# A PEER decoder layer on one core: 32 dots to a routing round, and one-hots made for four tokens at once

## The chip, the cores and the metric

The kernel runs on one core of a Trainium2 chip. The metric is the device time of one execution in microseconds (us). Three executions of the kernel before took 3110.98, 3111.89 and 3114.01 us; their median is 3111.89.

## The reference

The layer has a sequence of 1024 tokens, a model width of 1024, and all data in float32. A first half (convolution, gated mixing, an output projection) gives `x`. The second half, which the change concerns, is a mixer with retrieved experts:

```python
def peer_ffn(h, w_q, sub_keys, expert_u, expert_v):      # h: (1024 tokens, 1024)
    q = (hf @ w_q).reshape(T, PEER_HEADS, 2, D_HALF)     # 8 heads, two halves of 128
    s = jnp.einsum('thid,hind->thin', q, sub_keys)       # 128 keys for each half
    sv, si = lax.top_k(s, TOPK)                          # the best 16 of each half
    cand = (sv[:, :, 0, :, None] + sv[:, :, 1, None, :]).reshape(T, PEER_HEADS, TOPK * TOPK)
    cidx = (si[:, :, 0, :, None] * N_KEYS + si[:, :, 1, None, :]).reshape(...)
    top_s, pos = lax.top_k(cand, TOPK)                   # the best 16 pairs: 16 of 16384 experts
    eidx = jnp.take_along_axis(cidx, pos, axis=-1)
    gates = jax.nn.softmax(top_s)
    ...
        act = gelu(einsum('thkd,td->thk', expert_u[eb], hb)) * gb    # 128 dots of length 1024 per token
        return einsum('thk,thkd->td', act, expert_v[eb])             # and 128 weighted rows
```

The result is scaled, added to `x` and normalised.

## The kernel before

The 1024 tokens are 8 blocks of 128. After the first half the program goes through three stages, each a block of instructions for all engines with a barrier at its end.

**Routing** (`routing_block`). Block 0 is routed ahead; then come seven rounds, one for each of the blocks 1 to 7. In a round PE computes the queries and scores of a block in two groups of four heads (`query`), VectorE (DVE) finds the best keys (`choose_keys`), the best pairs (`choose_pairs`), turns positions into expert numbers (`decode`) and makes the gates (`gate`), and normalises and modulates the next block's `h` (`modulate`).

Between these pieces the experts of blocks 0 and 1 are already worked off. That work is cut into 16 units of one head, `n` = 0 to 15, eight for each block. `QuarterGather` lays a block's 128 tokens out as 32 tokens by four quarters of their experts, so that a unit is 16 gathers of 128 rows (512 KB each) from `expert_u`, 16 dots over 128x1024, and 16 gathers from `expert_v` which PE adds up into `y_ps`. There are 16 slots of 128x1024 (`Ring`, L904 and on). A slot's way is: an indirect DMA of U rows issued by GpSimd (POOL, L926), a dot by DVE that writes over the slot (L934), an indirect DMA of V rows into the same slot, and a `combine` on PE (L1078), which multiplies the slot with a diagonal of weights; then the slot is free for the next unit's U. The weights go from DVE's dots through a gelu (L1047) on ScalarE (ACT) and `weigh` (L1054) on DVE to `diagonal` (L1067) on ACT. POOL issues in a fixed order: 16 U of a unit, 16 V of it, then the next unit; a U waits for its slot's combine, a V for its dot.

Half a unit, eight dots, is a section. A round holds `PER_ROUND` = 3 sections, so 21 sections, ten units and a half, lie in the rounds. When unit 8 begins, the tokens are those of block 1: `load_h` brings their `h` in four DMAs (L1018), which must wait for the last dot of unit 7, and the sum `y_ps` of block 0 is copied and stored (L1291, L1219).

**The table** (`table_block`). Blocks 5 to 7 (384 tokens) are not gathered. For each of their tokens two one-hot matrices are made on DVE, `hot1` (the pair's first key, times its gate, L1721) and `hot2` (its second key, L1723); PE multiplies them (L1693) to a 128x128 table of gates over all experts. Four tokens, a quad, share a PSUM buffer of two, which ACT copies out (L1655); 24 quads make a part, which is stored in DRAM by one DMA of 6 MB (L1617). `by_pair`, from which the one-hots are made, comes through PE and ACT (L1645) after the routing. The remaining units (the second half of unit 10, and 11 to 15) are interleaved with the 96 quads by the list `QUADS`: so many quads behind each unit's dots. `COMBINE_AFTER` says after which of these quads PE combines four slots of the unit.

**Dense** (`dense_block`). PE runs all experts over blocks 5 to 7; DVE works off the gathered experts of blocks 2 to 4 beside it. A final block adds, normalises and stores.

## Time and profile before

| | |
|---|---|
| profiled execution | 3107.41 us, its span 3105.7 us |
| median of three executions | 3111.89 us |
| PE busy | 2494.0 us, 80% of the span |
| DVE busy | 2298.1 us, 74% |
| POOL busy | 1826.9 us, 59% |
| ACT busy | 616.1 us, 20% |
| DMA moved | 948.47 MB, 305 GB/s over the span |
| the seven routing rounds | about 687 to 1275 us |
| table stage with its tail | about 1275 to 1626 us |
| dense stage | about 1626 to 3085 us |

The shares of the span are averages over stages with different limits, so what a change in one stage is worth is read from that stage. Busy time counts work, not issuing or waiting. A wait for several things is put down to the one that came last.

### The profile page before, as it was taken

Reading aid. Unit: us, or ns where it says so; the run is one execution under the profiler, and the core shown is the slowest. Engines: PE = TensorE matmul, PEld = TensorE weight load, DVE = VectorE, ACT = ScalarE, POOL = GpSimd, SP = SyncE. Lnnn points to the kernel's source line nnn. Section 1 sums busy time; section 2 is a strip of 40 time slices with the busy share of each in tenths; the row PEclk is TensorE's granted clock in tenths of the full one; section 3 lists DMA queues with packets and bytes.
Section 4 is the critical chain, followed back from the end, with each engine's and each line's share of the span. In section 5 each row is a group of like instructions: output and inputs, shape, how many; then the busy total and the mean of one; then the engine's idle time right before and its main releaser. Section 6 shows DMA issues by size and latency. Waiting matters only on the chain. (4 is left out here: it accounts for less than half of the span.)

```text
span 3105.7 us, 36276 instructions
## 1 busy us (share of the span) xinstructions
PE 2494.0 (80%) x10823; PEld 1488.2 (48%) x10823; DVE 2298.1 (74%) x5560; ACT 616.1 (20%) x1137; POOL 1826.9 (59%) x1831
## 2 busy tenths in 40 slices
PE   6778987584666656456529999999999999999994
PEld 1545654383454434234315555555555555555552
DVE  0488998359889989899927677677667667776766
ACT  1212221212122222234311111111111111111113
POOL 0447767006666757676737666666656666666661
PEclk9889998797788778678759999999999999999997
DMA  9510003128898989899999999999999999999993
GB/s 333 210 55 0 0 0 149 61 55 295 337 349 296 367 293 361 306 382 413 385 367 367 376 400 410 374 410 368 410 371 411 409 370 410 370 410 367 410 409 146
DMA packets 286727, 948.47 MB, mean 305 GB/s; under 512 B 29742, under 2 KB 67170, under 8 KB 283033
## 3 DMA queue, kind: packets, MB, share of 16 engines
q0 software_dynamic: 184320, 671.17, 55.7%
q1 hardware_dynamic: 102296, 275.94, 23.3%
q8 instruction: 55, 0.90, 0.1%
q14 instruction: 56, 0.45, 0.0%
HBM read 904.25 MB, written 42.75 MB: 305 GB/s over the span
## 5 line engine op out<-in xcount | busy, mean ns | idle before, releaser
L926 POOL DMA_INDIRECT slots<-in_expert_v,wanted x640 | 797.3, 1246 | 329.5 <-issue 175.0
L926 POOL DMA_INDIRECT slots<-in_expert_u,wanted x640 | 693.2, 1083 | 488.7 <-issue 186.2
L934 DVE CUSTOM_DVE_ANT_0 slots<-slots,h 128x1024 f32<-128x1024 f32 x640 | 749.3, 1223 | 68.8 <-DMA slots<-in_expert_u,wanted 50.0
L1892 PE MATMUL s_dense_ps<-early,uT 128*128 128x384 f32 x2048 | 683.3, 487 | 0.0
L1901 PE MATMUL y_dense_ps<-early,coef_dense 128*128 128x512 f32 x1536 | 680.6, 592 | 1.5 <-DVE coef_dense L1956 1.5
L969 DVE SCALAR_TENSOR_TENSOR y_all<-slots,coef_d,y_all 128x1024 f32<-128x1024 f32 x384 | 495.3, 1290 | 29.9 <-DVE coef_dense L1956 13.3
L1892 PEld LDWEIGHTS s_dense_ps<-early,uT 128*128 128x128 f32 x2048 | 380.1, 191 | 238.7 <-issue 2.0
L1901 PEld LDWEIGHTS y_dense_ps<-early,coef_dense 128*128 128x128 f32 x1536 | 281.9, 190 | 308.9 <-issue 306.1
L1078 PE MATMUL y_ps<-slots,diag 128*32 128x512 f32 x1024 | 167.0, 789 | 186.0 <-DMA slots<-in_expert_v,wanted 158.9
L1850 ACT COPY uT<-uT_ps 128x512 f32<-128x512 f32 x256 | 149.3, 583 | 674.4 <-PE uT_ps L1884 674.4
L1956 DVE TENSOR_TENSOR coef_dense<-act_sb,g_tile 128x384 f32<-128x384 f32 x128 | 73.8, 577 | 248.1 <-ACT act_sb L1860 248.1
L1324 PE MATMUL q_ps<-h2T,w_proj 128*128 128x128 f32 x2048 | 249.2, 287 | 8.8 <-ACT h2T L1246 8.8
L1324 PEld LDWEIGHTS q_ps<-h2T,w_proj 128*128 128x128 f32 x2048 | 246.4, 203 | 19.7 <-ACT h2T L1246 11.5
L819 DVE SCALAR_TENSOR_TENSOR acc<-a,conv_taps,acc 128x128 f32<-128x128 f32 x720 | 246.5, 417 | 0.0
L1693 PE MATMUL table_ps<-hot 128*128 128x128 f32 x768 | 133.5, 313 | 108.2 <-DVE hot L1723 104.2
L1884 PEld LDWEIGHTS uT_ps<-ident,early 128*128 128x128 f32 x1024 | 128.5, 142 | 131.9 <-issue 114.0
L1860 ACT ACTIVATE act_sb<-s_dense_ps 128x384 f32<-128x384 f32 x128 | 62.9, 491 | 601.5 <-PE s_dense_ps L1892 601.5
L1693 PEld LDWEIGHTS table_ps<-hot 128*128 128x128 f32 x768 | 107.5, 202 | 147.4 <-DVE hot L1723 145.2
L1884 PE MATMUL uT_ps<-ident,early 128*128 128x128 f32 x1024 | 155.1, 274 | 23.4 <-PEq L1569 21.1
L1078 PEld LDWEIGHTS y_ps<-slots,diag 128*32 128x32 f32 x1024 | 35.3, 131 | 286.4 <-issue 245.0
L560 POOL TENSOR_SCALAR experts<-a,conv_taps 128x128 f32<-128x128 f32 x240 | 167.7, 700 | 0.0
L717 PE MATMUL wide_ps<-w_out_sb,yT 128*128 128x512 f32 x256 | 124.5, 649 | 20.7 <-DVE z L800 19.6
(205 smaller groups left out, 2236.2 us busy)
## 6 DMA issues: line engine op xcount, KB each, us to landing
early<-in_expert_u SPq DMA_DIRECT2D x128, 512.0 KB, 8.8
early<-in_expert_v SPq DMA_DIRECT2D x128, 512.0 KB, 7.0
g_tile<-table_scratch SPq DMA_DIRECT2D x64, 384.0 KB, 9.8
w_out_sb<-in_w_ada SPq DMA_DIRECT2D x8, 2048.0 KB, 9.1
table_scratch<-early SPq DMA_DIRECT2D x2, 6144.0 KB, 19.6
table_scratch<-part SPq DMA_DIRECT2D x2, 6144.0 KB, 20.5
slots<-in_expert_u,wanted POOLq DMA_INDIRECT x640, 9.4
slots<-in_expert_v,wanted POOLq DMA_INDIRECT x640, 9.5
```

Source lines behind the costliest of these rows:

```text
L560: ch.did(pool.tensor_scalar(tapped[:, w % 3, m - CT_DVE, :], a[:, m, w:w + P], k["conv_taps"][:, m, w:w + 1], None, ALU.mult))
L819: ins = dve.scalar_tensor_tensor(out=acc[:, m, :], in0=src, scalar=tap, in1=acc[:, m, :], op0=ALU.mult, op1=ALU.add)
L926: pool.indirect_dma_start(self.slots[:, j, :], None, table, bass.IndirectOffsetOnAxis(ap=self.wanted[:, p, j:j + 1], axis=0)).then_inc(sel ...
L934: dve.tensor_tensor_reduce(out=slot, in0=slot, in1=h, scale=1.0, scalar=0.0, op0=ALU.mult, op1=ALU.add, accum_out=dots[:, j:j + 1]).then_i ...
L969: dve.scalar_tensor_tensor(out=y, in0=self.ring.slots[:, j, :], scalar=self.coef[:, p, j:j + 1], in1=y, op0=ALU.mult, op1=ALU.add).then_in ...
L1078: ins = pe.matmul(y_ps[g * self.TG:(g + 1) * self.TG, i, :], self.diag[:, j % self.DIAGS, :], self.ring.slots[:, j, i * BANK:(i + 1) * BAN ...
L1324: last = pe.matmul(q_ps[:, j, :], w_q[:, t, q * P:(q + 1) * P], hT[:, t, :], start=(t == 0), stop=(t == DT - 1))
L1693: pe.matmul(table_ps[w % 2][:, q, :], hot2[:, t % OH, :], hot1[:, t % OH, :], start=True, stop=True).then_inc(hot_used, 1)
L1850: act.copy(uT[:, s % 2, half * HALF:(half + 1) * HALF, :], uT_ps[:, :, :]).then_inc(uT_ready, 1)
L1884: ins = pe.transpose(uT_ps[:, t, :], u_tile[:, s % RING, at * P:(at + 1) * P], ident[:, :])
L1892: ins = pe.matmul(s_ps[:, :], uT[:, s % 2, t, :], hT[:, t, :], start=(t == 0), stop=(t == DT - 1))
L1901: ins = pe.matmul(y_ps[d][i][:, :], coef[:, s % 2, d * P:(d + 1) * P], v_tile[:, s % RING, i * BANK:(i + 1) * BANK], start=first, stop=last)
```

## The change

`PER_ROUND` goes from 3 to 4: 28 sections, 14 units, lie in the seven rounds, and two units, 14 and 15, are left to the table stage. A round's four sections stand around the same pieces of routing, in another order on DVE, ACT and PE. The switch from block 0 to block 1 falls on the first section of round 5 instead of the second of round 6, with the reload of `h` and the store of `y` in SP's loop. In the table stage 14 quads come ahead of any dot (they start when all of `by_pair` is there), then the dots of unit 14, 50 quads, the dots of unit 15, 32 quads. The second half of unit 13 is combined after the first two quads. `hots` takes a quad: one `tensor_tensor` makes `hot2` for four tokens, from `keys` and `by_pair` both spread by zero strides, then four `tensor_scalar` make `hot1`; PE waits for `hot2_ready` at each quad, and DVE waits once for a quad instead of once for a token. In the diff the three pieces of `round` are those of ACT, PE and DVE, in this order.

```diff
-PER_ROUND = 3
+PER_ROUND = 4
...
-        SWITCH = 2 * HEADS // PER_ROUND + 1
+        SWITCH = 2 * HEADS // PER_ROUND
...
-                if b == SWITCH:
+                if b == SWITCH + 1:
                     sp.wait_ge(ga.ring.u_used, HEADS * TOPK)
                     ga.load_h(sp, h_dram[1])
-            sp.wait_ge(y_copied, 1)
-            sp.dma_start(y_dram, y_sb).then_inc(y_stored, 16)
+                    sp.wait_ge(y_copied, 1)
+                    sp.dma_start(y_dram, y_sb).then_inc(y_stored, 16)
...
             def round(b, more=True):
-                s0, s1, s2 = sections(b)
+                s0, s1, s2, s3 = sections(b)
...
                 if more:
                     norm(b + 1)
+                if s0 == y_at:
+                    act.wait_ge(ga.ring.slot_free, (HEADS + 1) * TOPK)
+                    act.copy(y_sb, y_ps[:, :, :].rearrange("p a n -> p (a n)")).then_inc(y_copied, 1)
                 diagonals(s0)
+                gelu(s1)
                 spread_out(b, 0)
-                gelu(s1)
                 if more:
                     turned(b + 1)
                 diagonals(s1)
...
+                gelu(s2)
                 if more:
                     query(b + 1, 0)
-                gelu(s2)
+                diagonals(s2)
+                gelu(s3)
                 spread_out(b, 1)
                 softmax(b)
...
                 combine(s0)
                 if more:
                     turn(b + 1)
+                combine(s1)
+                if more:
                     query(b + 1, 0)
-                combine(s1)
+                combine(s2)
...
                 dots(s0)
                 choose_keys(b, 0)
                 weigh(s0)
+                dots(s1)
                 choose_pairs(b, 0)
-                dots(s1)
                 if more:
                     modulate(b + 1)
+                weigh(s1)
+                if s0 == y_at:
+                    dve.wait_ge(y_stored, 16)
                 decode(b, 0)
-                weigh(s1)
+                dots(s2)
                 choose_keys(b, 1)
-                dots(s2)
+                weigh(s2)
+                dots(s3)
                 choose_pairs(b, 1)
-                gate(b, s2)
+                gate(b, s3)
...
-        QUADS = (12, 20, 20, 20, 18, 6)
+        QUADS_AHEAD = 14
+        QUADS = (50, 32)
...
                     if q == 0:
+                        pe.wait_ge(hot2_ready, w + 1)
                         pe.wait_ge(quad_taken, w + 1)
...
-            def hots(t):
-                dve.wait_ge(hot_used, t + 1)
-                dve.tensor_scalar(hot1[:, t % OH, :], keys[:, :], by_pair[:, 0, t:t + 1], by_pair[:, 2, t:t + 1],
-                                  ALU.is_equal, ALU.mult)
-                dve.tensor_scalar(hot2[:, t % OH, :], keys[:, :], by_pair[:, 1, t:t + 1], None,
-                                  ALU.is_equal).then_inc(hot_ready, 1)
+            def hots(w):
+                t, o = w * QUAD, w % (OH // QUAD) * QUAD
+                shape = [P, QUAD, NK]
+                dve.wait_ge(hot_used, t + QUAD)
+                dve.tensor_tensor(hot2[:, o:o + QUAD, :], keys[:, :].unsqueeze(1).to_broadcast(shape),
+                                  by_pair[:, 1, t:t + QUAD].unsqueeze(2).to_broadcast(shape), ALU.is_equal
+                                  ).then_inc(hot2_ready, 1)
+                for q in range(QUAD):
+                    dve.tensor_scalar(hot1[:, o + q, :], keys[:, :], by_pair[:, 0, t + q:t + q + 1],
+                                      by_pair[:, 2, t + q:t + q + 1], ALU.is_equal, ALU.mult).then_inc(hot_ready, 1)
```

On POOL's queue, where the routing ends and the table stage begins, the kernel before issues this (`wanted<-picked` is the staging of a unit's row numbers, L926 the gathers, L1094 the end of the routing block):

```order
L1031 COPY wanted<-picked 128x16
L926 DMA slots<-in_expert_u,wanted 128x1024 x16
L926 DMA slots<-in_expert_v,wanted 128x1024 x8
L1094 UNCONDITIONAL_BRANCH
L75 ISA
L1626 UNCONDITIONAL_BRANCH
L1628 IOTA keys_i 128x128
L926 DMA slots<-in_expert_v,wanted 128x1024 x8
```

and the changed kernel this:

```order
L926 DMA slots<-in_expert_u,wanted 128x1024 x16
L926 DMA slots<-in_expert_v,wanted 128x1024 x16
L1094 UNCONDITIONAL_BRANCH
L75 ISA
L1629 UNCONDITIONAL_BRANCH
L1631 IOTA keys_i 128x128
L1031 COPY wanted<-picked 128x16
```

The block's end no longer cuts a unit in two; three units and a half have moved ahead of it, and two stand behind it.

On DVE, at the start of the table stage, the kernel before has this behind the last cast of `halves` (L934 is a dot with its sum; `coef` is a `weigh`):

```order
L1718 CAST halves_and_y<-halves_and_y 128x2x128
L934 ISA slots,dots<-slots,h 128x1024
L934 ISA dots 128x1
L1721 TENSOR_SCALAR hot<-keys,by_pair 128x128
L1723 TENSOR_SCALAR hot<-keys,by_pair 128x128
L1054 TENSOR_TENSOR coef<-dots_gelu,weights 128x8
```

with eight dots and four pairs of one-hots, of which one stands here. The changed kernel has:

```order
L1718 CAST halves_and_y<-halves_and_y 128x2x128
L1723 TENSOR_TENSOR hot<-keys,by_pair 128x512
L1727 TENSOR_SCALAR hot<-keys,by_pair 128x128 x4
L934 ISA slots,dots<-slots,h 128x1024
L934 ISA dots 128x1
```

where the second and third row stand 14 times before the first dot. The dots that lay between `halves` and the first one-hot are gone, and a quad is five instructions instead of eight.

## Rows read from the trace of the kernel before

**Rows 1.** Stretches: bounds, length, PE, PEld, DVE, ACT, POOL busy, PEclk, DMA, GB/s
```profile
1029.00:1110.00 81.00, 50.44 (x380) 38.61 (x376) 74.49 (x289) 18.71 (x38) 51.61 (x51) 0.82 0.89 332
...
1296.00:1562.00 266.00, 157.11 (x1016) 107.36 (x1008) 258.09 (x890) 110.16 (x180) 187.76 (x169) 0.81 1.00 390
1562.00:1626.00 64.00, 19.47 (x112) 9.86 (x112) 11.99 (x50) 7.91 (x15) 16.77 (x19) 0.61 0.92 375
1626.00:3085.00 1459.00, 1436.33 (x4608) 782.58 (x4608) 1027.69 (x1318) 208.95 (x418) 930.76 (x780) 0.99 0.97 381
```
**Rows 2.** Waits, POOL 687 to 1275, DVE 1275 to 1640: total us, times, longest
```profile
POOL slots L926 <- PE y_ps L1078: 81.3, 14, 17.3
POOL slots L926 <- DVE dots L934: 18.7, 4, 5.6
...
DVE h L1741 <- PE y_ps L1078: 32.5, 1, 32.5
DVE y_all L1945 <- PEq L1569: 20.2, 1, 20.2
```
**Rows 3.** Timeline of DVE in round 1: start, us, line, op, out<-in
```profile
700.51 1.23 DVE L934 CUSTOM_DVE_ANT_0 slots<-slots,h 128x1024 f32<-128x1024 f32 x1 [12.70 <-DMA slots<-in_expert_u,wanted]
...
712.97 1.64 DVE L1373 MAX8 top<-scores 128x8 f32<-128x128 f32 x8
...
723.12 0.61 DVE L1400 TENSOR_TENSOR beaten<-top 128x64 f32<-128x64 f32 x3
...
729.85 1.22 DVE L934 CUSTOM_DVE_ANT_0 slots<-slots,h 128x1024 f32<-128x1024 f32 x1
...
739.01 1.22 DVE L1365 TENSOR_TENSOR h<-h,g 128x1024 f32<-128x1024 f32 x1
...
741.41 1.22 DVE L1433 TENSOR_TENSOR onehot<-spread,sixteen 128x2048 bf16<-128x2048 bf16 x1
...
746.25 1.63 DVE L1373 MAX8 top<-scores 128x8 f32<-128x128 f32 x8
```
**Rows 4.** DMA rate in 40 slices of 1565 to 1640 us
```profile
GB/s 409 411 411 411 398 406 411 443 450 450 452 452 454 439 450 293 398 415 415 406 409 411 411 411 409 411 409 409 387 90 4 0 0 227 210 271 72 251 245 253
```
**Rows 5.** Timeline of POOL's issues, one during dots and one without
```profile
1542.93 1.99 POOL L926 DMA_INDIRECT slots<-in_expert_v,wanted  x1 [0.30 <-issue]
...
1551.05 0.94 POOL L926 DMA_INDIRECT slots<-in_expert_v,wanted  x1 [0.30 <-issue]
```
**Rows 6.** Line L926: all its U issues; its busy time in one round
```profile
L926 POOL DMA_INDIRECT slots<-in_expert_u,wanted x640: 932/1014/1985, 695.6 to 2995.1; - x160
...
1029.00:1110.00 81.00, 51.40 (x50) 0.82 0.89 332
```
**Rows 7.** Timeline of PE: a group of queries
```profile
966.47 15.47 PE L1324 MATMUL q_ps<-h2T,w_proj 128*128 128x128 f32 x128
```
**Rows 8.** Timeline of DVE: the first dot of unit 8
```profile
1147.76 1.23 DVE L934 CUSTOM_DVE_ANT_0 slots<-slots,h 128x1024 f32<-128x1024 f32 x1 [11.20 <-DMA slots<-in_expert_u,wanted]
```
**Rows 9.** Timeline of DVE and ACT: start of the table stage
```profile
1284.04 0.23 DVE L1712 CAST keys<-keys_i 128x128 f32<-128x128 int32 x1 [9.19 <-POOL keys_i L1628]
...
1288.93 0.48 ACT L1645 COPY by_pair<-pair_ps 128x384 f32<-128x384 f32 x1 [1.05 <-PE pair_ps L1685]
...
1296.07 0.33 DVE L1721 TENSOR_SCALAR hot<-keys,by_pair 128x128 f32<-128x128 f32 x1
1296.32 0.27 DVE L1723 TENSOR_SCALAR hot<-keys,by_pair 128x128 f32<-128x128 f32 x1
1296.52 0.33 DVE L1721 TENSOR_SCALAR hot<-keys,by_pair 128x128 f32<-128x128 f32 x1
```
**Rows 10.** Groups of instructions: busy us, mean ns, idle before
```profile
L780 DVE TENSOR_TENSOR vn<-vn,rows 128x512 f32<-128x512 f32 x8 | 6.6, 827 | 0.3
...
L776 DVE TENSOR_TENSOR cc<-cc,std 128x512 f32<-128x512 f32 x8 | 5.5, 691 | 0.3
```
**Rows 11.** DMA issues, 1565 to 1640 us: KB each, median us to landing
```profile
table_scratch<-part SPq DMA_DIRECT2D x1, 6144.0 KB, 20.3
```

More of the change, by code:

```diff
@@ L1338, in round @@
             def round(b, more=True):
-                s0, s1, s2 = sections(b)
+                s0, s1, s2, s3 = sections(b)
                 if s0 > 0:
@@ L1605, in table_block @@
         hot_ready = sem("hot_ready")
+        hot2_ready = sem("hot2_ready")
         hot_used = sem("hot_used")
@@ L1629, in _ @@
             ring = ga.ring
-            ring.issue(pool, ring.v, FIRST, FIRST % 2, range(ga.width, TOPK))
-            for n in range(FIRST + 1, CARRIED):
+            for n in range(FIRST, CARRIED):
                 ga.stage(pool, n, n % 2)
@@ L1655, in take_quad @@
                 act.copy(to, table_ps[w % 2][:, :, :]).then_inc(quad_taken, 1)
+            for j in range(TOPK // 2, TOPK):
+                ga.diagonal(act, FIRST - 1, j)
+            for q in range(QUADS_AHEAD):
+                take_quad(q)
             for n in range(FIRST, CARRIED):
-                if n > FIRST:
-                    ga.gelu(act, n, 0)
+                ga.gelu(act, n, 0)
                 for j in range(TOPK // 2):
@@ L1663, in _ @@
                 for q in range(QUADS[n - FIRST]):
-                    take_quad(sum(QUADS[:n - FIRST]) + q)
-                    if n == FIRST and q == WEIGH_AFTER:
-                        for j in range(TOPK // 2, TOPK):
-                            ga.diagonal(act, n, j)
-                    if FIRST < n < CARRIED - 1 and q - 1 in COMBINE_AFTER[0:2]:
+                    take_quad(QUADS_AHEAD + sum(QUADS[:n - FIRST]) + q)
+                    if q - 1 in COMBINE_AFTER[0:2]:
                         k = 2 + COMBINE_AFTER.index(q - 1)
@@ L1671, in _ @@
                             ga.diagonal(act, n, j)
-                if n == CARRIED - 1:
-                    for j in range(TOPK // 2, TOPK):
-                        ga.diagonal(act, n, j)
         @block.tensor
@@ L1694, in quad @@
                               ).then_inc(hot_used, 1)
-            for k in range(2):
-                ga.combine(pe, FIRST, k, y_ps)
+            for q in range(2):
+                quad(q)
+            for k in range(2, 4):
+                ga.combine(pe, FIRST - 1, k, y_ps)
+            for q in range(2, QUADS_AHEAD):
+                quad(q)
             for n in range(FIRST, CARRIED):
                 for q in range(QUADS[n - FIRST]):
-                    quad(sum(QUADS[:n - FIRST]) + q)
-                    if n == FIRST and q in COMBINE_AFTER[0:2]:
-                        ga.combine(pe, n, 2 + COMBINE_AFTER.index(q), y_ps)
-                    if n > FIRST:
-                        for k in range(4):
-                            if q == (COMBINE_LAST if n == CARRIED - 1 else COMBINE_AFTER)[k]:
-                                ga.combine(pe, n, k, y_ps)
+                    quad(QUADS_AHEAD + sum(QUADS[:n - FIRST]) + q)
+                    if q in COMBINE_AFTER:
+                        ga.combine(pe, n, COMBINE_AFTER.index(q), y_ps)
         @block.vector
```

30 lines of the change are left out of this document (10 added, 20 removed).

## The prediction

> **What bounds the kernel now.** The page's slices show where the regimes change, so I read them first, then the stretches between those edges, then the waits, then single instructions. Seven routing rounds lie between the instruction that finishes block 0's gates and the one that finishes block 7's, 687 to 1275 us. An ordinary one takes 81 us [rows 1]: DVE is busy for 74.5 of it, POOL for 51.6, DMA for 0.89. Nothing is full; DVE sets the round, with a few microseconds of waiting in it. In the table stage, 1296 to 1562, DVE is busy 258.1 of 266 and is the bound. From 1562 to 1626 all compute idles (DVE 12.0 of 64) while DMA, at 0.92, moves data: a tail. In the dense stage, 1626 to 3085, PE is busy 1436 of 1459. The change does not touch that stage, so it moves as a whole, and the question is when it starts.
>
> The waits [rows 2] name the holes. In the rounds POOL, which issues every gather in a fixed order, waits 81.3 us for PE's combine and 18.7 for dots: 100 over seven rounds, 14.3 of slack in each. Behind the routing DVE waits 32.5 us for the last combine and 20.2 for the block's end; these 52.7 us are most of the tail.
>
> **The rounds: what 8 more dots cost.** A round's pieces on DVE are read off the starts of instructions [rows 3]: 8 dots from 729.85 to 739.01, 9.16 us; choosing keys from 712.97 to 723.12, 10.15; choosing pairs to 729.85, 6.73; modulating to 741.41, 2.40; decoding with its weighing to 746.25, 4.84. With 24 dots these make 27.5 + 20.3 + 13.5 + 2.4 + 9.7 = 73.4 of the 81 us. The other 7.6 are the gate, gaps and waits; I count 5 of them as DVE's own. With 32 dots its own round is then 82.6 + 5 = 87.6. Dots that chase landings go at the landing pace: on its plateau DMA moves 409 to 411 GB/s [rows 4], which is 1.28 us for a gather of 0.524 MB against 1.145 for a dot. For two of the four sections that adds 16 x 0.13 = 2 us: 89.6.
>
> POOL's own round is 64 issues and two stagings. An issue takes 0.94 + 0.30 = 1.24 us; one that begins inside a dot takes 1.99 + 0.30 = 2.29 [rows 5]. In the ordinary round 50 issues are busy 51.4 us [rows 6], 4.4 above 50 x 0.94, so about four are held up. With a third more dots and a POOL that pauses less, I take 10. The sum is 64 x 1.24 + 10 x 1.05 + 2 for the stagings = 91.9. DMA's own round is 64 gathers and three blocks of h, 67 x 0.524 = 35.1 MB, 85.6 us at 410 GB/s. The three stand at 89.6, 91.9 and 85.6, and the chain through them decides.
>
> I follow it from the first U issue of a round at 0, with sections s0 to s3, U and V being the gathers from the two tables. POOL: U0 0 to 10, U1 to 20, V0 to 32, V1 to 44, U2 45 to 55, U3 to 65, V2 to 77, V3 to 90, the next U0 at 91 to 92. A first landing comes 4.9 us after its issue (695.6 [rows 6], the dot at 700.51 [rows 3]). DVE: s0 5 to 16, keys to 26, s1 to 35, pairs, modulate and decode to 49, s2 50 to 62, keys to 72, s3 to 81, pairs and gate to about 96, just when the next s0 has landed. PE's combines, ahead of and behind queries of 15.5 us [rows 7], end at 10, 38, 56 and 87, in each case at or before the time at which POOL needs the slots (15, 45, 60, 91). So POOL's slack is used up, its waits go, and I take 92 us a round. The moves inside a round (s1 ahead of the pairs, weighing ahead of decode, diagonals and gelu on ScalarE in a new order) cost nothing as long as those margins of some 4 us hold; without them POOL stops, and every gather behind it.
>
> The reload of h for units 8 to 15 moves from the second section of round 6 to the first of round 5. Before, DVE stood 11.2 us there [rows 8], by the trace for a gather that shared DMA with those loads, although keys and pairs (17 us) lay between the loads' release and the first dot. Now pairs and gate (15 us) do, so I keep 10 us. The store of y stays behind those loads on SP; behind it there waits the next block's h, 30 us away. DVE's wait for that store stands ahead of decode, 40 us into the round: nothing, at most some 7 us. The last instruction of round 7 comes at 695.6 + 6 x 92 + 10 + 96 - 2.4 (no modulate) = 1351 instead of 1275: +76.
>
> **The one-hots.** A hot1 holds DVE for 0.25 us and a hot2 for 0.20 (starts at 1296.07, 1296.32, 1296.52 [rows 9]), so four tokens cost 1.82. The new form keeps four hot1, 1.02, and makes hot2 in one instruction over 128x512. The nearest rows, float32 tensor_tensors of that size [rows 10], take 691 to 827 ns; as with the dots (1.22 long, 1.145 apart) starts come some 0.08 sooner. I take 0.61, the row that also spreads a small operand; bounds 0.50 and 0.75. A group is 1.63, 96 groups 156.5, instead of 175: 18 us less, between 5 and 29. The Trainium skill, VectorE: DVE Perf Modes, section The perf-mode tier table, speaks against this edit: in float32 tensor_scalar has a doubled mode and tensor_tensor has none. Worked out from that page's cycle formulas, an estimate, four tensor_scalars cost 0.51 us and the large instruction 0.69, a loss of 17 us. The rows give 0.80 for the four. PE's new wait on hot2_ready has a group's four matmuls and perhaps a combine behind it, and DVE now runs at most one group ahead. A matmul of this size takes PE 15.47/64 = 0.24 us [rows 7], a group 0.97; only where a combine of 2 to 3.6 us stands between two groups is PE late, eight times by 0.6 to 1: I put 6 us.
>
> **The table stage.** Before: from 1275 to 1626, 351 us. After, from round 7's last instruction: 1.5 for the block change, since the last V gathers were issued 6 us before DVE's end (at most the 9.2 of before [rows 9]); 5.4 from the keys to by_pair (1284.04 to 1289.41 [rows 9]), which 8 dots covered and nothing does now; 156.5 of one-hots; 32 dots, 36.6; the 6 of waits. DVE ends at 206. The last part of the table is issued 1.5 later, takes 20.3 to land [rows 11] and the block's end 2: 230. The old tail, the last combine and then 16 U gathers, now lies beside 32 groups, 52 us. What DMA has to move there, 16.8 MB of V and U, 12.6 of table, 5.8 of tiles and 1.6 of h, is 90 us at 410 GB/s from 129 on: it ends at 219, just inside. So the stage loses 351 - 230 = 121 us.
>
> **Sum.** +76 - 121 = -45, on an execution of 3107.4 (its span 3105.7 and 1.7 around it), so 3062.4. The runs' median is 3111.9, 4.5 above that execution; the forecast goes with it: 3067.
>
> **Rivals.** (a) *POOL saturates.* If each issue that begins in a dot is held up, 36.6 us of dots hold 16 of them and DVE's other long instructions three: 79.4 + 20 + 2, less two or three us where dots chase landings, 98.5 a round. For it: the 1.99 us row. Against: 50 issues lost only 4.4 us to 24 dots. 6.5 x 7 = 46 us more: 3113, no change. The Trainium skill, SBUF — State Buffer, section Who interferes with whom, has the rule: a DVE instruction with two SBUF inputs blocks a GpSimd instruction that reads SBUF until it is done. The 1.99 us row agrees; by the rule alone this rival would be the forecast. (b) *The combine stays late.* PE does its queries ahead of a section's combine, and POOL's order is rigid. If POOL's waits of 14.3 us a round [rows 2] come on top of its 91.9, a round is 106 and all is lost from 98.4 on: 7 x 14.3 = 100 us more, 3167, slower. For it: those waits are there in all rounds together. Against it: they arise where POOL is early. (c) *The grouped hot2 loses* 17 us instead of gaining 18: 3102. (d) *DVE alone sets the round*, 88 us: 28 less, 3039.
>
> **How the numbers follow.** Forecast 0.66; its own range, rounds of 90 to 95 and 10 us either way on the tail, is 3047 to 3098. (a) 0.13, (b) 0.10, (c) 0.03, (d) 0.08. The range 3037 to 3108 leaves out (b) and most of (a). A measurement of this kernel can tell 0.2%, 6 us, from no change. Faster: forecast, (c), (d) and some of (a), 0.80. Within: most of (a), 0.09. Slower: (b) and the rest of (a), 0.11.
>
> **What would show it.** Ends of rounds 90 to 95 us apart; POOL's waits for the combine under 20 us in seven rounds together; issues held up about 10 times a round; a hot2 near 0.69 us long; no wait above 5 us for the last combine; the dense stage starting near 1582 and as long as before. Rounds above 98 us or a table stage above 250 would make the prediction wrong.

## The result, and the profile after

The changed kernel takes 3091.2 us, the median of four executions (3090.82 to 3092.21). The kernel before, on the same chip, takes 3112.95 (3110.98 to 3115.04). The ratio is 0.9934 (0.9923 to 0.9946): faster by 21.8 us. The forecast was 3067, 45 less than before: it had the sign, and twice the size. The two profiled spans, 3105.7 and 3089.6, are 16.1 us apart: the three parts below make -17.7, and the first gates come 1.6 us later.

| from one mark to the next | before | after | change | forecast |
|---|---|---|---|---|
| first to last gates: seven rounds | 587.5 | 672.5 | +85 | +76 |
| last gates to the dense stage | 352.1 | 248.7 | -103.4 | -121 |
| dense stage to the end | 1479.0 | 1479.7 | +0.7 | 0 |

The marks are the starts of the last instruction of `gate` (L1470 after, L1472 before) and of DVE's first instruction in the dense stage. Two ordinary rounds of the changed kernel answer to [rows 1], with the same columns.

```profile
893.60:987.00 93.40, 59.94 (x428) 39.19 (x424) 83.09 (x305) 20.50 (x47) 72.81 (x67) 0.79 0.99 376
987.00:1080.30 93.30, 58.58 (x428) 39.09 (x420) 83.17 (x306) 20.50 (x47) 71.67 (x67) 0.81 1.00 364
```

The same for POOL's issues at line L926 alone, as in [rows 6]:

```profile
893.60:987.00 93.40, 72.10 (x65) 0.79 0.99 376
```

DVE is busy 83.1 of 93.4 us. POOL's issues are busy 72.1; with 0.30 us between two of them, 64 x 0.30 = 19.2, and 2 for stagings that is 93.3 of the 93.4 us; in the second round the same sum is 70.95 + 21.2 = 92.2 of 93.3. The 72.1 are 11 more than 65 x 0.94, where the prediction had put 10.5 for issues held up. POOL waits for hardly anything else any more; against [rows 2] its waits from 688 to 1362 are these (total us, times, longest):

```profile
POOL slots L926 <- PE y_ps L1078: 8.0, 7, 6.2
POOL slots L926 <- DVE dots L934: 7.9, 4, 3.8
```

The table stage, on DVE: the two kinds of one-hot, as groups (busy us, mean ns, idle before).

```profile
L1727 DVE TENSOR_SCALAR hot<-keys,by_pair 128x128 f32<-128x128 f32 x384 | 109.5, 376 | 0.0
L1723 DVE TENSOR_TENSOR hot<-keys,by_pair 128x512 f32<-128x512 f32 x96 | 68.2, 710 | 30.3 <-PE table_ps L1693 26.9 <-ACT by_pair L1647 3.4
```

DVE's waits from 1340 to 1625, which answer to [rows 2]:

```profile
DVE hot L1723 <- PE table_ps L1693: 26.9, 9, 16.0
DVE y_all L1949 <- PEq L1571: 19.3, 1, 19.3
```

The wait for the last combine (32.5 us in [rows 2]) is gone. A grouped hot2 is 710 ns long. But DVE waits 26.9 us for PE, 16.0 of it at once. The cause stands in POOL's timeline (start, us, line; in brackets the idle time before). The first row is the first V issue of unit 14, beside that unit's dots, with the second; the last two are the same issues of unit 15.

```profile
1395.89 1.14 POOL L926 DMA_INDIRECT slots<-in_expert_v,wanted  x1 [8.68 <-DVE dots L934]
1397.33 1.99 POOL L926 DMA_INDIRECT slots<-in_expert_v,wanted  x1 [0.30 <-issue]
...
1497.47 12.64 POOL L926 DMA_INDIRECT slots<-in_expert_v,wanted  x1 [49.38 <-DVE dots L934]
1510.41 4.95 POOL L926 DMA_INDIRECT slots<-in_expert_v,wanted  x1 [0.30 <-issue]
```

Unit 15's first dot starts at 1495.35, the thirteenth, behind the weighing of the first half, at 1509.18. One issue lasts 12.64 us, until 1510.11, a microsecond into that dot; the next lasts until 1515.36, 1.4 us after the last dot's end. Before, no issue of this line was over 2.00 us. So V is late: its last tile is asked for at 1535.39, behind the third table store, and PE stands at the unit's last combine until V has landed.

```profile
1534.65 0.33 SPq L1620 DMA_DIRECT2D table_scratch<-early  x1
...
1557.22 3.36 PE L1078 MATMUL y_ps<-slots,diag 128*32 128x512 f32 x16 [14.18 <-DMA slots<-in_expert_v,wanted]
```

The one-hots stand behind PE: these are DVE's 16.0 us. I call the long issues the lock-out.

### The profile page after: what moved, and what is told of

The parts are those of the page before. It is cut to its first block and busy times, and to the rows that moved or that the text cites. A ratio compares the mean times of both kernels' runs of the same rounds, so it can differ in the third digit from the quotient of the medians.

```text
span 3089.6 us, 35994 instructions
## 1 busy us (share of the span) xinstructions
PE 2492.0 (81%) x10823; PEld 1479.0 (48%) x10823; DVE 2279.9 (74%) x5272; ACT 618.0 (20%) x1137; POOL 1861.4 (60%) x1831
## 5 line engine op out<-in xcount | busy, mean ns | idle before, releaser
L926 POOL DMA_INDIRECT slots<-in_expert_v,wanted x640 | 797.1, 1245 | 381.8 <-issue 175.0
L926 POOL DMA_INDIRECT slots<-in_expert_u,wanted x640 | 722.9, 1130 | 384.3 <-issue 179.6
L934 DVE CUSTOM_DVE_ANT_0 slots<-slots,h 128x1024 f32<-128x1024 f32 x640 | 750.4, 1227 | 82.0 <-DMA slots<-in_expert_u,wanted 63.6
L1078 PE MATMUL y_ps<-slots,diag 128*32 128x512 f32 x1024 | 185.8, 873 | 240.0 <-DMA slots<-in_expert_v,wanted 172.1
L1322 PEld LDWEIGHTS q_ps<-h2T,w_proj 128*128 128x128 f32 x2048 | 234.6, 195 | 14.9 <-issue 11.9
L1322 PE MATMUL q_ps<-h2T,w_proj 128*128 128x128 f32 x2048 | 237.3, 279 | 2.2 <-ACT h2T L1242 2.2
L1888 PE MATMUL uT_ps<-ident,early 128*128 128x128 f32 x1024 | 155.2, 274 | 21.8 <-PEq L1571 19.5
L1693 PE MATMUL table_ps<-hot 128*128 128x128 f32 x768 | 119.4, 304 | 63.4 <-DVE hot L1727 62.0
L717 PE MATMUL wide_ps<-w_out_sb,yT 128*128 128x512 f32 x256 | 125.2, 652 | 21.2 <-DVE z L800 20.1
## 6 DMA issues: line engine op xcount, KB each, us to landing
table_scratch<-early SPq DMA_DIRECT2D x2, 6144.0 KB, 21.2
```

Of the source, the lines that this page charges most:

```text
L926: pool.indirect_dma_start(self.slots[:, j, :], None, table, bass.IndirectOffsetOnAxis(ap=self.wanted[:, p, j:j + 1], axis=0)).then_inc(sel ...
L934: dve.tensor_tensor_reduce(out=slot, in0=slot, in1=h, scale=1.0, scalar=0.0, op0=ALU.mult, op1=ALU.add, accum_out=dots[:, j:j + 1]).then_i ...
L1078: ins = pe.matmul(y_ps[g * self.TG:(g + 1) * self.TG, i, :], self.diag[:, j % self.DIAGS, :], self.ring.slots[:, j, i * BANK:(i + 1) * BAN ...
L1322: last = pe.matmul(q_ps[:, j, :], w_q[:, t, q * P:(q + 1) * P], hT[:, t, :], start=(t == 0), stop=(t == DT - 1))
L1693: pe.matmul(table_ps[w % 2][:, q, :], hot2[:, t % OH, :], hot1[:, t % OH, :], start=True, stop=True).then_inc(hot_used, 1)
L1888: ins = pe.transpose(uT_ps[:, t, :], u_tile[:, s % RING, at * P:(at + 1) * P], ident[:, :])
```

## The experiments

Each is the changed kernel with one edit, unless said otherwise. "Theory 1" and "the rival" are those of the expectation printed ahead of each result. A ratio is to the kernel before, run beside it on the same chip; a difference in us is to the changed kernel's 3091.2 unless said otherwise. The medians of the kernel before on the chips used lie between 3107.8 and 3114.6 us, so a difference of a few us between runs on different chips decides nothing by itself. The experiments are grouped by question: what sets a round, what the table stage lost, what each part is worth alone, and what can be had.

**V by plain loads in half of the slots.** In routing, SyncE loads the V tiles of slots 8 to 15, as 128 consecutive rows and not the chosen ones, and POOL issues slots 0 to 7 only.

```diff
-                ga.ring.issue(pool, ga.ring.v, n, n % 2)
+                ga.ring.issue(pool, ga.ring.v, n, n % 2, range(ga.width))
...
+                    sp.dma_start(ga.ring.slots[:, j, :], ga.ring.v[at:at + P, :]).then_inc(ga.ring.plain[j], 16)
```

> In the routing rounds the V tiles of 8 of a unit's 16 slots are fetched by plain loads of 128 consecutive rows, issued by SyncE, in place of gathers issued by GpSimd: the bytes stay, half of the V gather's rows are not the chosen ones, and GpSimd has 48 issues a round in place of 64. Theory 1 (GpSimd's issues set the round of the changed kernel: 64 x 1.24 us and some 10 us of held-up issues): a round falls to what VectorE and the DMA engines want, 86 to 90 us against 93.4, over 7 rounds 25 to 50 us, so 3040 to 3066 us. Rival (the chain from the dots through softmax, decode and combine sets the round): rounds stay at 93 us and the time within 6 us of the changed kernel's 3091.

3086.35 us (3078.16 to 3091.71), ratio 0.9916 (0.9889 to 0.9943). The same two rounds:

```profile
888.60:978.50 89.90, 60.12 (x428) 39.54 (x424) 82.74 (x305) 20.40 (x47) 54.58 (x50) 0.78 1.00 393
978.50:1066.90 88.40, 61.02 (x428) 39.19 (x424) 82.82 (x306) 20.41 (x47) 54.86 (x50) 0.79 1.00 393
```

POOL's largest wait from 689 to 1353 (L936 is L926 of the unedited kernel):

```profile
POOL slots L936 <- PE y_ps L1091: 155.2, 36, 11.9
```

With 48 issues POOL waits 155 us for PE, and these rounds are 3.5 and 4.9 us shorter, as theory 1 said of the rounds. Its time, 3040 to 3066, was missed: the total gained 5 us and not 25. Round 5 grew to 106.8 us, with a wait of 21.5 us for the reload of h, whose loads share SyncE's queue with the plain ones, and the lock-out came again (17.88 us).

**Half of V's bytes.** V gathers of the routing rounds bring 512 columns, of other rows than the chosen ones, so half of V's bytes are left out; 64 issues a round remain.

```diff
-            pool.indirect_dma_start(self.slots[:, j, :], None, table,
+            short = table is self.v and isinstance(n, int) and n < IN_ROUTING // 2
+            rows = table.rearrange("e (h d) -> (e h) d", h=2) if short else table
+            pool.indirect_dma_start(self.slots[:, j, 0:D // 2 if short else D], None, rows,
```

> The changed kernel with each V gather of the routing rounds cut to 512 of its 1024 columns (and of other rows than the chosen ones, so that half of V's bytes are left out); GpSimd still has 64 issues a round, and the DMA engines a quarter less to move. Theory 1 (GpSimd's issues set the round): rounds stay at 91 to 95 us between the reload rounds, the time within 8 us of 3091. Rival (what set the round was the rate at which the DMA engines serve gathers, and the lighter gathers of e1_plain_v were what helped there): rounds fall to the 85.6 to 90 us of that run or below, 3040 to 3070 us.

3080.38 us (3077.63 to 3084.97), ratio 0.9906 (0.9887 to 0.9924). Its two rounds:

```profile
888.90:984.00 95.10, 60.53 (x428) 39.69 (x424) 82.87 (x306) 20.51 (x47) 73.63 (x67) 0.75 0.82 282
984.00:1077.00 93.00, 58.93 (x428) 39.29 (x420) 83.33 (x306) 20.52 (x47) 72.43 (x67) 0.81 0.86 289
```

DMA falls from 0.99 and 1.00 to 0.82 and 0.86, POOL's work stays, and so do the rounds: the transfers did not set them; with the run before, POOL's issues did. Of the 13.7 us between this profile's span and that of the changed kernel 9.6 are in the table stage, which had no lock-out here, 1.8 in the rounds and 1.8 ahead of them.

**A pause ahead of unit 15's dots.**

```diff
             for n in range(FIRST, CARRIED):
+                if n > FIRST:
+                    dve.wait_ge(quad_taken, 2 + QUADS_AHEAD + QUADS[0])
```

> The changed kernel with one wait added: VectorE waits, ahead of the last unit's dots in the table stage, until GpSimd has taken the last one-hots, which costs VectorE 1 to 3 us of idle time. Theory 1 (VectorE's long run without a pause is what holds up GpSimd's issues of V): the issues during the last unit's dots go out every 2 us as in the unit before, the issue of 12.64 us falls to about 2, the wait of 16.02 us for the combine to under 3, and the time falls by 11 to 15 us to 3076 to 3080. Rival (the held-up issues have another cause, GpSimd's idling before them or the table store): the 12.64 us issue and the 16 us wait stay and the time is 3091 to 3094 us.

3084.46 us (3081.96 to 3087.25), ratio 0.991 (0.9891 to 0.9929), 6.7 us less than the changed kernel and short of the 3076 to 3080 of theory 1. What DVE waits for, `quad_taken`, counts the quads that ScalarE has copied out. The first two V issues of unit 15:

```profile
1500.49 1.14 POOL L926 DMA_INDIRECT slots<-in_expert_v,wanted  x1 [51.10 <-DVE dots L934]
1501.94 1.99 POOL L926 DMA_INDIRECT slots<-in_expert_v,wanted  x1 [0.30 <-issue]
```

DVE's waits from 1360 to 1610:

```profile
DVE y_all L1951 <- PEq L1571: 31.2, 1, 31.2
DVE hot L1723 <- PE table_ps L1693: 6.7, 9, 4.0
```

The lock-out is gone and the 26.9 us for PE are 6.7, but only a third of these 20 us is in the time: the wait at the stage's end rose from 19.3 to 31.2. The same wait 15 quads earlier (`if w == QUADS_AHEAD + QUADS[0] - 15: dve.wait_ge(quad_taken, 2 + w)`):

> The changed kernel with one wait added: 15 quads (24 us) ahead of the last unit's dots VectorE waits until TensorE and ScalarE have taken every one-hot made so far. Theory 1 (what holds up the issues of V builds up over VectorE's run since its last pause; the unit before starts its dots some 16 us after a pause of 2.6 us and has no issue over 2 us): the longest V issue is under 3 us, the grouped one-hots before the dots stay under 0.72 us long, the wait for the combine is under 3 us, and the time is 3074 to 3086. Rival (only a pause right ahead of the dots helps): an issue over 8 us and a wait over 10 us remain, 3090 to 3094 us.

3088.85 us (3083.21 to 3092.86). In its profile the lock-out is gone too, with waits of 6.3 and 30.1 us; but its times reach up to those of the changed kernel, past the 3074 to 3086 of theory 1. Neither run shows that the pause did it, since the lock-out stays away by itself too (below).

**Fewer quads before unit 15.**

```diff
-        QUADS = (50, 32)
+        QUADS = (20, 62)
```

> The changed kernel with 20 quads of one-hots before the last unit's dots and 62 after them, in place of 50 and 32: the last unit's dots, and so its V issues, lie 49 us earlier and away from the second table store. Theory 1 (the held-up V issues are what lets the last combine come 16 us late): the V tiles have landed long before the combine, the 16.02 us wait is under 2 us, and the time is 3072 to 3076 us. Rival (the 16 us are taken up elsewhere, by the table's own matrix products or stores): the wait for TensorE stays over 10 us in sum beyond the others and the time is 3086 to 3093 us.

3074.79 us (3070.75 to 3075.92), ratio 0.9874 (0.9855 to 0.9892): 16 less, the time that theory 1 gave. That it is not the held-up issues that make it comes out below. (The table store that both expectations call the second is the third of four.) And `(35, 47)`:

> The changed kernel with 35 quads before the last unit's dots and 47 after. Theory 1 (run since the last pause): the dots start some 33 us after the last pause of 0.3 us, against 57 us in the changed kernel and 8 us with 20 quads; the hold-up is at most part of the 12.64 us (1 to 6 us), V has landed before the second table store goes out, the wait for the combine is under 3 us, 3072 to 3078 us. Rival (the hold-up comes whenever the dots follow quads of one-hots without a wait for U, as with 50 quads): an issue over 8 us again, though with 47 quads behind it no wait for the combine from it, and 3076 to 3084 us.

3076.11 us (3074.51 to 3077.73), without a lock-out, inside theory 1's range. Both have the short wait at the end; with 20 and 62 DVE's waits from 1360 to 1600 are:

```profile
DVE y_all L1949 <- PEq L1571: 18.6, 1, 18.6
DVE hot L1723 <- PE table_ps L1693: 6.4, 9, 3.5
```

**The two parts alone.** The kernel before with the grouped hot2, and the changed kernel with hot2 made token by token.

> The kernel before with the grouped second one-hots alone, its rounds of 34 dots and its table stage left as they are. Theory 1 (in the kernel before the end of the table stage hangs on the landing of the last V tiles, with the DMA engines full, and not on VectorE): the 18 us that the grouped one-hots take off VectorE are worth 4 to 10 us, so 3103 to 3109 us. Rival (they are worth what they take off VectorE): 3094 to 3097 us.

> The changed kernel with its second one-hots made token by token again, as before; the rounds of 32 dots and the table stage's two units stay. The grouped one-hots take 0.39 us x 4 - 0.61 us, some 0.2 us a token and 18 us in all, off VectorE. Theory 1 (in this table stage VectorE is what is waited for, so the two parts of the change add): 3074.8, the time without the held-up issues, + 18 = 3093 where the hold-up goes with the grouping, or 3091 + 18 = 3109 where it stays. Rival (the table stage hangs on DMA transfers, as in the kernel before, where the grouping alone was worth 0.6 us): within 5 us of 3091.

The grouping alone: 3112.81 against 3113.38, ratio 1.0005 (0.9995 to 1.0015): no gain, where theory 1 had 4 to 10 us and the rival all 18. What DVE no longer works it waits: 2.5 us more for the last combine (35.0 for 32.5), 7.5 more for U rows to land (14.9 for 7.4) and 8.9 more for PE in front of the one-hots (9.2 for 0.3). There the stage ends on transfers. The rounds alone: 3104.22 (3093.19 to 3115.94), ratio 0.9967 (0.9948 to 0.9987); four of ten times are 3093 to 3095 and six 3103 to 3116, about the two figures of theory 1, and the profiled one, 3107.86, has the lock-out (12.63 us). By the medians, -7 and 0 make -22 together, so the parts do not add. How far the rounds alone carry depends on the lock-out's share of the executions: by the lower four times they bring 17 to 18 us, but no profile shows what those four had.

**The changed kernel again, and a later combine.** The second has this edit in TensorE's order.

```diff
-                    if q in COMBINE_AFTER:
-                        ga.combine(pe, n, COMBINE_AFTER.index(q), y_ps)
+                    after = COMBINE_AFTER if n == FIRST else (3, 6, 20, 28)
+                    if q in after:
+                        ga.combine(pe, n, after.index(q), y_ps)
```

> The changed kernel once more, unchanged: is the hold-up in the last unit there in every execution? Theory 1 (it decides itself by a few tens of nanoseconds between the first V issue and the dots): mostly there, as in the four earlier times of 3091 to 3092 us, with perhaps a time 10 to 14 us shorter among them. Rival (it is fixed by the order of instructions): every time within 2 us of 3091, and the profile has an issue of 12.6 us again.

> The changed kernel, where the last unit's third and fourth combine stand after quads 20 and 28 of TensorE's order in place of 9 and 12. Theory 1 (the 16 us are the price of TensorE standing at a combine, ahead of the one-hots, whose V tiles come late; the hold-up of the issues itself costs nothing more): the hold-up may stay, with V landing at 1550 to 1557 us the combine after quad 28 (about 1560) does not wait, VectorE's wait falls from 16 to under 4 us and the time is 3075 to 3081 us. Rival (late V tiles also hold up the end, as in the kernel before, where the last combine ended the stage): the wait moves to VectorE's wait for the last combine, over 8 us, and the time is 3085 to 3092 us.

Again: 3090.14 us (3086.78 to 3095.5), the profiled execution 3089.2, and this time no lock-out. The late combine: 3085.67 (3085.13 to 3092.02), no lock-out either, so it could not test what it was for. The changed kernel's waits from 1360 to 1610, in this second profile:

```profile
DVE y_all L1949 <- PEq L1571: 30.2, 1, 30.2
DVE hot L1723 <- PE table_ps L1693: 5.2, 9, 2.6
```

Its stretches from 1520 to the stage's end:

```profile
1520.00:1560.00 40.00, 33.66 (x239) 25.19 (x240) 38.68 (x116) 23.04 (x30) 29.77 (x26) 0.91 0.94 358
1560.00:1577.00 17.00, 12.88 (x83) 10.78 (x82) 17.00 (x51) 10.91 (x11) 0.00 (x0) 1.00 1.04 393
1577.00:1607.40 30.40, 0.37 (x2) 0.40 (x3) 0.18 (x1) 0.64 (x1) 0.00 (x0) 0.53 1.03 410
```

This decides what the lock-out cost. The last gates stand at 1367.8 in this profile (the rounds vary from one execution to the next, here by 5 us in sum, and the two ordinary ones are 96.2 and 94.9 us), so DVE is done 209 us after them, not 229, and then waits 11 us longer (30.2 against 19.3): of the 20 us of the lock-out 9 are left in the stage, 239.6 us instead of 248.7, and with the longer rounds 2 in the execution. The short-rows run, set against this profile, has the same table stage (239.1) and rounds 7 us shorter in sum; its two ordinary rounds take 95.1 and 93.0 us, where the changed kernel's take 93.3 to 96.2. DMA is at 0.94 to 1.04 from 1520 to the end, and the last table store stands behind what was asked for before it. With 20 and 62 quads the same stretches read:

```profile
1520.00:1560.00 40.00, 30.85 (x198) 26.06 (x196) 40.00 (x124) 25.61 (x26) 0.00 (x0) 1.00 0.60 235
1560.00:1577.00 17.00, 12.59 (x80) 10.67 (x80) 16.60 (x50) 11.30 (x11) 0.00 (x0) 1.00 0.71 268
1577.00:1595.20 18.20, 0.34 (x2) 0.37 (x3) 0.00 (x0) 0.06 (x1) 0.00 (x0) 0.53 0.95 384
```

Unit 15's V and unit 16's U, 16.8 MB, have moved 49 us forward, DMA has room, and the last store has the engines to itself. SyncE's queue shows both sides. First the second profile of the changed kernel, then 20 and 62 quads; the loads from `hT_scratch` are the dense stage's first.

```profile
1559.30 12.84 SPq L1555 DMA_DIRECT2D early<-hT_scratch  x3
...
1581.12 0.43 SPq L1620 DMA_DIRECT2D table_scratch<-part  x1
```

```profile
1554.34 2.03 SPq L1555 DMA_DIRECT2D early<-hT_scratch  x3
...
1577.08 0.34 SPq L1620 DMA_DIRECT2D table_scratch<-part  x1
```

With the engines full the loads hold SyncE, so the last store is issued 3.5 us after ScalarE's last copy (1577.64) instead of at once, and it then takes 25.1 us to land instead of 17.0: these two make the 11.6 us by which the waits of 30.2 and 18.6 differ. All seven profiles with 50 and 32 quads, the loads ahead of the store and no lock-out have a landing of 25.0 to 28.2 us and a wait of 29.2 to 31.3; the four with 20 and 62 or 35 and 47 quads, and the loads there too, have a wait of 18.6.

**The dense stage's first loads after the last store.** 5.6 MB; then the same in the kernel with both edits (below).

```diff
             for c in range(NCHUNK):
                 sp.wait_ge(quad_taken, (c + 1) * NQ + 2)
                 sp.dma_start(table_dram[c], part[c % 2][:, :, :]).then_inc(part_stored[c % 2], 16)
-                if c == NCHUNK - 2:
-                    sp.wait_ge(part_stored[0], 16 * (NCHUNK // 2) + 16)
-                    tiles.load(sp)
+            sp.wait_ge(part_stored[0], 16 * (NCHUNK // 2) + 16)
+            tiles.load(sp)
```

> The changed kernel, where SyncE issues the dense stage's first loads (5.6 MB) after the last table store and not before it. Theory 1 (after VectorE's end the table stage waits for the last store behind a backlog in the DMA engines, these loads part of it): the wait of VectorE at the stage's end, 19 to 30 us, falls to 16 to 20 us in an execution without held-up issues, the stage ends 5 to 12 us earlier, and the dense stage then starts later on its loads, so that 0 to 8 us are left of it: 3083 to 3091 us. Rival (the store itself takes that long): the wait stays and the time is 3090 to 3100 us.

> The two edits of e12_serial_and_20_62 with the dense stage's first loads issued after the last table store. Theory 1 (with 20 and 62 quads the DMA engines are free ahead of the last store, 0.60 to 0.71 busy, and the loads have long landed, so that moving them only makes the dense stage wait for them): 4 to 14 us above e12_serial_and_20_62. Rival (the store still stands behind them): 2 to 6 us below it.

The first: 3096.75 (3079.03 to 3100.19), 5.5 more than the changed kernel, in the rival's range. Its six times are 3079, 3083 and four from 3096 to 3100; the profiled one, 3098.85, has the lock-out (17.89 us). What the lower two had was not seen. The second: 3063.68 (3063.12 to 3067.77), 7.4 above the same kernel without this edit (3056.3), as theory 1 has it. But in both profiles the wait at the end is 25.3 us, where theory 1 of the first had 16 to 20 for an execution without held-up issues. The store is not what takes longer: in both it lands in 17.2 us. SyncE does, by issuing the loads behind it, as in the second:

```profile
1560.56 0.33 SPq L1622 DMA_DIRECT2D table_scratch<-part  x1
1560.93 16.87 SPq L1557 DMA_DIRECT2D early<-hT_scratch  x3
...
1582.79 1.38 SPq L1566 DMA_DIRECT2D h<-h_scratch  x3
```

The first three of them hold its queue until the store has landed (1577.8), and the stage ends at 1585.4, 1.2 us after the last issue; the dense stage then waits 9.6 us for `h`. So this edit adds a wait for SyncE's queue, and neither profile tests the backlog: the store lands as fast without the edit, in 17.0 us both with the lock-out and with 20 and 62 quads.

**Gaps between dots.** In the table stage, ahead of every dot but the first:

```diff
+                    if j:
+                        dve.wait_ge(ga.ring.u_used, n * TOPK + j)
                     ga.dot(dve, n, j)
```

> The changed kernel, where each dot of the table stage's two units starts only when the dot before it has ended (a dot lasts 1.23 us and now starts 1.146 us after the one before). Cost: 32 x about 0.13 us = 4 us of VectorE. Theory 1 (GpSimd's issues of V get through only where dots leave a gap; overlapped dots can shut them out for 12 dots on end): issues during these dots take 0.9 to 1.0 us instead of 1.98, none is over 2, the wait for the combine is under 3 us, and the time is 3078 to 3084 us. Rival (the hold-up has to do with the run of one-hots ahead of the dots, and not with their overlap): a first issue over 8 us again, the wait of 16 us too, 3093 to 3096 us.

3088.57 us (3085.44 to 3092.56), above the 3078 to 3084 of theory 1. Issues beside unit 15's dots are hardly held up; here too the wait at the stage's end is long, 29.2 us:

```profile
1502.88 1.26 POOL L926 DMA_INDIRECT slots<-in_expert_v,wanted  x1 [54.25 <-DVE dots L934]
1504.45 0.97 POOL L926 DMA_INDIRECT slots<-in_expert_v,wanted  x1 [0.30 <-issue]
```

The same in the routing rounds, ahead of seven dots in eight:

```diff
+                    if j % ga.width:
+                        dve.wait_ge(ga.ring.u_used, (s // 2) * TOPK + j)
                     ga.dot(dve, s // 2, j)
```

> The changed kernel, where in the routing rounds each dot but the first of its eight starts only when the dot before it has ended; the table stage is left. VectorE's work in a round grows by 56 x about 0.13 us = 7.5 us, GpSimd's held-up issues (10 to 12 a round, 1.0 us more each) go. Theory 1 (GpSimd sets the round at 93 us with VectorE 2 to 4 us behind it): GpSimd's round falls to about 82 us, VectorE's rises from 88 to 90 to 95 to 98, so VectorE sets it and the time is 3100 to 3125 us; GpSimd's waits for dots and combine grow by over 60 us in sum. Rival (the gaps cost VectorE nothing, since it waits for tiles anyway, and free GpSimd): rounds fall to 86 to 90 us and the time to 3050 to 3075 us.

3067.17 us (3063.11 to 3067.77), ratio 0.9854 (0.9833 to 0.9874): 24 us less, where my theory said 10 to 34 more. A round, and its issues at L926:

```profile
885.10:975.10 90.00, 56.84 (x428) 38.92 (x424) 84.85 (x305) 20.40 (x47) 63.42 (x66) 0.82 1.00 389
```

```profile
885.10:975.10 90.00, 62.99 (x64) 0.82 1.00 389
```

64 issues take 63.0 us instead of 65 in 72.1; POOL's sum is 63.0 + 19.2 + 2 = 84.2, and it waits 37.2 us for PE again. DVE's dots start 1.267 apart instead of 1.146, 56 x 0.12 = 6.8 us more a round, but DVE had the room. The rival was right. What I had wrong was DVE's own round: 88 to 90 in the expectation, while its row in the changed kernel says 83.1, with some 2 of waits that are not for landings. And in the kernel before:

> The kernel before, with the dots of its routing rounds kept from overlapping. Theory 1 (before, a round of 80 to 84 us was set by VectorE and by GpSimd's wait for the combine, not by its issues; 56 to 60 gaps of 0.12 us are 7 us more of VectorE a round): rounds 3 to 7 us longer, the time 3120 to 3160 us or, where the table stage takes it up, no less than 3112. Rival (held-up issues cost the rounds before too): rounds shorter and 3095 to 3105 us.

3097.29 us (3095.44 to 3099.98), ratio 0.9957 (0.9943 to 0.9971), 13.8 us less than the kernel before beside it: against theory 1 again, and in the rival's range. By the marks, its rounds are 3.5 us shorter in sum, and DVE's wait at the start of the table stage, for an instruction behind POOL's last issues, is 3.0 us where it was 9.2 [rows 9]; the dense stage starts 11 us earlier. Held-up issues cost time before too, at the seam rather than in the rounds.

**Together.** Gaps in the rounds and 20 and 62 quads; then gaps ahead of every second dot only (`if j % 2:`).

> The changed kernel with two edits together: in the routing rounds each dot but the first of its eight starts only when the one before has ended, and 20 quads stand before the last unit's dots with 62 after. Theory 1 (the first takes GpSimd's held-up issues out of the rounds, the second takes the last unit's V tiles and the next unit's U tiles out of the DMA queue ahead of the last table store; two places, so they add): 3091 - 24 - 16 = 3051 us, 3046 to 3056; routing ends at about 1342 and the table stage takes 230 to 234 us. Rival (the DMA engines take back part, since both bring transfers forward into a stretch that is full): 3058 to 3070 us.

> The kernel of e12_serial_and_20_62 with a gap ahead of every second dot only (28 to 32 of a round's 64). Theory 1 (with all the gaps VectorE sets the round: 84.8 us busy, 1.5 us of the wait for the spread ahead of the one-hots, and short waits, 89 to 91; GpSimd has 62.5 us of issues and waits 40 us for the combine, so there is slack on its side): VectorE gets 3 to 4 us a round back, issues are held up half as often, a round falls to 87 to 89 us and the time to 3038 to 3052 us. Rival (one overlapped pair is enough to hold up an issue that falls on it, so GpSimd's rounds return to 92 to 93 us): 3060 to 3072 us.

All gaps: 3056.3 us (3054.53 to 3058.78), ratio 0.9827 (0.9809 to 0.9844). The two edits add to within 6 us; the table stage takes 230 us, the forecast's figure. Half the gaps: 3053.6 (3052.36 to 3054.28), ratio 0.9826 (0.9809 to 0.9842), between the two expectations. Its round:

```profile
884.70:975.10 90.40, 55.59 (x428) 38.81 (x424) 84.37 (x305) 20.41 (x47) 63.41 (x66) 0.84 1.01 393
```

POOL is at 63.4 as with all gaps, so a gap at every second dot is enough for it; that the round is no shorter for it, with DVE's 3 us back, is not explained. Either kernel beats both of the case's, by some 55 us and 35 us.

## Why the prediction was half right

- **The round, 92 us.** Right in kind: POOL's slack is used up, its waits go (16 us of 100 are left), and its own sum is the round. The size was short: ordinary rounds take 93.3 and 93.4 us in the first profile, 96.2 and 94.9 in the second. The seven rounds are 9 us longer than forecast in the first, 6.5 of them in round 2 (98.5 us), in which POOL issues 69 gathers instead of 65 and DVE waits 11.4 us for landings instead of 6.8 in round 3; in the second they are 14 longer. The reload's stall was 9.46 us, as kept [rows 8]. The short-rows run, with DMA at 0.82 and 0.86, showed that DMA did not set it.
- **DVE's own round, 89.6.** Too high by some 4 us: 83.1 busy and 2 of waits other than for landings. It did no harm to the forecast, but it hid that DVE could give POOL time. Rival (d), with DVE alone setting 88, needs POOL's held-up issues gone first.
- **Rival (a), every issue beside a dot held up.** Not here: 11 us of delay in a round, not 20. The Trainium skill, SBUF — State Buffer, section Who interferes with whom, has a DVE instruction with two SBUF inputs contend with a GpSimd instruction that reads SBUF, under an exclusive lock. The rows agree that overlapped dots hold an issue up: with gaps between the dots it takes 0.97 us, without them 1.99. They do not agree on for how long: by that rule an issue would wait for the dot that it meets, but 1.99 us is more than one dot, 12.64 more than ten, and with gaps of some 0.04 us it is hardly held up though dots run beside it nearly all the time. The measured lengths decide.
- **The one-hots, 18 us.** A group takes 1.63 us and the grouped hot2 0.71, as put. Beside the rounds' change they were worth 13 us of the time by the medians (3104.2 to 3091.2) and 16.5 between the two profiled executions, which both have the lock-out; alone nothing.
- **The table stage, 230 us: the step that failed.** Two of its terms. *6 us of waits*: 26.9 in the first profile, 5.2 in the second; the lock-out was not in the working. *DMA's 90 us from 129 on, ending at 219, just inside*: mis-sized, and this is what the time hangs on. In the second profile the first V issue of unit 15 comes at 138 after the last gates (1505.70 - 1367.8), DMA moves 169 GB/s until 1520 and 358 until 1560, not 410, and all is through at 1607.4, 102 us later: 240, outside DVE's 209. The bytes were about right, some 36 MB by these stretches for 36.8. The forecast had DVE end at 206 and the last part land at its own pace; it lands behind the queue, 30 us after DVE's end and not 24. Where the backlog was moved away the stage took 229 to 232 us, the 230 of the forecast, though by another sum: DVE ends later than put, and the store lands in 17 us and not 20.3.
- The sum: +9 in the rounds and +17.6 in the table stage make 26.6 of the 28.9 us by which the profiled execution (3091.3) is over the 3062.4 of the working; 1.6 more lie ahead of the first gates and 0.7 in the dense stage. In the second profile (3089.2) the two are +14.3 and +8.5. So the forecast's size fails by both terms, the round of 92 and the end of the table stage, in shares that change from one execution to the next.

**Left open.** What decides whether the lock-out comes. It was in the profile of the changed kernel, of the plain loads, of the rounds alone and of the late first loads, and in none of the others. The first V issue starts 2.02 to 2.12 us after unit 15's first dot with the lock-out, and 2.02 to 2.04 without it where dots overlap; a pause shortly before is not needed for it to stay away. That it cannot come where dots have gaps is argued, not shown. Why the rounds of the same program differ by 5 us in sum is open too.

## What to carry to other kernels

Add up what DMA has to move into a stretch from the instant at which the first of it can be issued, at the rate that the trace shows there and not at the plateau. Here that sum came to 219 of 230 us beforehand and to 240 when measured: the margin of 11 us was not there. Where transfers end last, what helps is to move them forward, not to shorten compute. When one queue's issues have become the bound, look at what else they share with the engine beside them: in a round here, 6.8 us of gaps between dots took 9 us off the issues. Before costing an edit on an engine, take its own need from busy time in the stretch, not from the sum of its pieces with a margin.

## What the runs showed of the hardware

- An indirect DMA's issue on POOL lasts 0.94 us, 1.99 beside dots that start 1.146 us apart, 0.97 beside dots that start 1.267 apart, and now and then 12.6 or 17.9 us, as long as 11 or 15 dots. The long ones were always the first V issue of unit 15, behind 49 to 61 us in which POOL idled, as it does there without one too.
- The same program has such a long issue in one execution and not in the next.
- The last table store, 6 MB, landed in 17.0 to 17.7 us where little else was under way, and in 25.0 to 28.2 behind a backlog. SyncE's issue of three loads of 512 KB each right behind it lasted 16.9 us; where the engines had room it lasted 2.0.
